# Order of SyncE's queue before the out projection, and who makes the mixer's heads, tails and diagonals

## The edit

Heads and tails of the convolutions (three columns each) are copied by ScalarE beside its own copies, and PSUM banks are given back by ScalarE alone. The diagonal matrices of the mLSTM's convolution are made on the host and loaded through GpSimd's queue, one load of 128 x 1,024 values for each unit and pass, where VectorE made them. In SyncE's queue, the stores of the values and of small states come first; the first load of X goes behind the fourth store, the second behind the eighth, the others after all stores have landed; the store of `C32` stays last.

```diff
@@ tensor_program
-                e.wait_ge(DVE.sem, DVE.at("diag", q, u, j))
+                e.wait_ge(in_dg.sem, in_dg.at(q, u))
-   columns(..., *((ACT, "x", 0, u, j, ti) if ti < 2 else (DVE, "rtail", 0, u, j)))
+   columns(..., ACT, "x", 0, u, j, ti)
...
@@ scalar_program, copy_x (copy_u alike, with ub and mtail)
                 if ti == 0:
...
+                    e.wait_ge(DVE.sem, DVE.at("const") if q == 0 else DVE.at("tails"))
+                    e.activation(xrb[:, j, 1:4], rtail[:, 2 * u + j, :], AF.Copy).then_inc(ACT.sem, ACT.up("head_x", q, u, j))
...
+                if ti == 2:
+                    e.wait_ge(ACT.sem, ACT.at("head_x", q, u, j))
+                    t = e.activation(rtail[:, 2 * u + j, :], PS[:, b, n - 3:n], AF.Copy)
                 t.then_inc(ACT.sem, ACT.up("x", q, u, j, ti))
@@ vector_program: tail_x, tail_u, head, diagonals and their calls go
-                if j == 0:
-                    e.wait_ge(ACT.sem, ACT.at("x", q, u, j, 2))
+                e.wait_ge(ACT.sem, ACT.at("x", q, u, j, 2))
...
+            e.wait_ge(ACT.sem, ACT.at("u", 0, 3, 1, 2))
             for t in (hcar[:, :], rtail[:, :, :], mtail[:, :, :]):
                 e.tensor_scalar(t, t, maskc[:, 0:1], None, op0=ALU.mult).then_inc(DVE.sem, DVE.up())
+            DVE.note("tails")
@@ gpsimd_program
+            def load_diagonals(q, u):
+                if u > 0:
+                    e.wait_ge(PE.sem, PE.at("uc", q, u - 1, 1, 1))
+                elif q == 0:
+                    e.wait_ge(DVE.sem, DVE.at("xn", 0, 15))
+                else:
+                    e.wait_ge(PE.sem, PE.at("uc", 0, 3, 1, 1))
+                    e.wait_ge(DVE.sem, DVE.at("hS"))
+                e.dma_start(out=diag[:, :, :, :], in_=dg_d[u]).then_inc(in_dg.sem, in_dg.up(q, u, by=16))
+            DIAG_BEFORE = {4: (0, 0)}       # then ahead of the loads of v of u = 1, 2, 3 in both passes,
+            DIAG_BEFORE[HI[("o", 0)]] = (1, 0)
...
@@ sync_program
-            e.wait_ge(PE.sem, PE.at("xn1 end"))
-            for i in range(2):
-                e.dma_start(out=X[:, i * 4:i * 4 + 4, :], ...)
-            e.wait_ge(DVE.sem, DVE.at("mn2"))
-            e.dma_start(out=X[:, 12:16, :], ...)
             e.dma_start(out=oph_d, in_=hcar[:, :])...
+            e.wait_ge(ACT.sem, ACT.at("u", 1, 3, 1, 2))
             e.dma_start(out=oprc_d, in_=rtail[:, :, :])...
...
             for m in range(8):
                 e.wait_ge(DVE.sem, DVE.at("mv", m))
                 e.dma_start(out=omv_d[:, m * 256:(m + 1) * 256]..., in_=ost2[m % 2][:, :, :])...
+                if m == 3:
+                    e.wait_ge(PE.sem, PE.at("xn1 end"))
+                    load_X(0)
+            load_X(1)
             for t in out_mem:
                 e.wait_ge(t.sem, t.at("end"))
-            e.dma_start(out=X[:, 8:12, :], ...)
+            load_X(2)
+            load_X(3)
             e.wait_ge(DVE.sem, DVE.at("Cout", 3))
             e.dma_start(out=opC_d, in_=C32[:, :, :, :])...
```

More of the change, by code:

```diff
@@ L119, in build_program @@
     m01_d = DI("mask01", [128, 128])
+    dg_d = DI("conv_diag", [4, 128, 2, 4, 128])
     w_in_d = DI("w_in", [20, 128, 16, 256])
@@ L166, in build_program @@
         in_const, in_lw, in_wqk, in_wT = tally("in_const"), tally("in_lw"), tally("in_wqk"), tally("in_wT")
-        in_g = tally("in_g")
+        in_g, in_dg = tally("in_g"), tally("in_dg")
         in_h = [tally("in_h%d" % i) for i in range(4)]
@@ L579, in tensor_program @@
             gb = [take_in(acc0, ("g", 0, ti), ACT, "g", 0, ti) for ti in range(3)]
-            xb = [take_in(acc0, ("x", 0, 0, 0, ti), *((ACT, "x", 0, 0, 0, ti) if ti < 2 else (DVE, "rtail", 0, 0, 0))) for ti in range(3)]
+            xb = [take_in(acc0, ("x", 0, 0, 0, ti), ACT, "x", 0, 0, 0, ti) for ti in range(3)]
             for c in range(16):
@@ L595, in tensor_program @@
                     if u > 0 or j > 0:
-                        columns(acc0, "x", (0, u, j, ti), slot, xn0, j, ti, *((ACT, "x", 0, u, j, ti) if ti < 2 else (DVE, "rtail", 0, u, j)))
+                        columns(acc0, "x", (0, u, j, ti), slot, xn0, j, ti, ACT, "x", 0, u, j, ti)
                     if s == 5:
@@ L602, in tensor_program @@
                     j, ti = divmod(s - 6, 3)
-                    columns(acc0, "u", (0, u, j, ti), slot, xn0, j, ti, *((ACT, "u", 0, u, j, ti) if ti < 2 else (DVE, "mtail", 0, u, j)))
+                    columns(acc0, "u", (0, u, j, ti), slot, xn0, j, ti, ACT, "u", 0, u, j, ti)
                     if s == 11:
@@ L800, in tensor_program @@
                     j, ti = divmod(s, 3)
-                    columns(acc, "x", (1, u, j, ti), slot, xn1, j, ti, *((ACT, "x", 1, u, j, ti) if ti < 2 else (DVE, "rtail", 1, u, j)))
+                    columns(acc, "x", (1, u, j, ti), slot, xn1, j, ti, ACT, "x", 1, u, j, ti)
                     if s == 5:
@@ L807, in tensor_program @@
                     j, ti = divmod(s - 6, 3)
-                    columns(acc, "u", (1, u, j, ti), slot, xn1, j, ti, *((ACT, "u", 1, u, j, ti) if ti < 2 else (DVE, "mtail", 1, u, j)))
+                    columns(acc, "u", (1, u, j, ti), slot, xn1, j, ti, ACT, "u", 1, u, j, ti)
                     if s == 11:
@@ L1137, in copy_u @@
                         e.wait_ge(PE.sem, PE.at("uc", *((q, u - 1, j, 1) if u > 0 else (0, 3, j, 1))))
+                    e.activation(ub[:, j, 1:4], mtail[:, 2 * u + j, :], AF.Copy).then_inc(ACT.sem, ACT.up("head_u", q, u, j))
                 t = e.activation(ub[:, j, 4 + t0:4 + t0 + n], PS[:, b, 0:n], AF.Copy)
@@ L1140, in copy_u @@
                     t = e.activation(uS[:, 2 * u + j, :], PS[:, b, n:n + NS], AF.Copy)
+                if ti == 2:
+                    e.wait_ge(ACT.sem, ACT.at("head_u", q, u, j))
+                    t = e.activation(mtail[:, 2 * u + j, :], PS[:, b, n - 3:n], AF.Copy)
                 t.then_inc(ACT.sem, ACT.up("u", q, u, j, ti))
@@ L1592, in conv @@
                 step()
[L1594 to L1620, removed]
             def lru_state(q, cg):
@@ L1681, in pass0_slot @@
                 if s == 2:
-                    tail_x(acc0, 0, u, 0)
                     conv(acc0, 0, u, 0)
@@ L1685, in pass0_slot @@
                     first_states(u - 1)
-                if s == 5:
-                    tail_x(acc0, 0, u, 1)
                 if (u, s) == (0, 5):
@@ L1692, in pass0_slot @@
                     conv(acc0, 0, u, 1)
[L1693 to L1700, removed]
                 if s == 11:
@@ L1958, in mixer_slot @@
                     if s == 2:
-                        tail_x(acc, 1, u, 0)
                         conv(acc, 1, u, 0)
-                    if s == 5:
-                        tail_x(acc, 1, u, 1)
                     if s == 7:
@@ L1966, in mixer_slot @@
                         conv(acc, 1, u, 1)
[L1967 to L1972, removed]
                     if s == 10:
                         lru_sum(2 * u)
-                    if s == 11:
-                        tail_u(acc, 1, u, 1)
                     if s == 15:
@@ L2250, in load_C @@
                 e.dma_start(out=Cst[tok % 2][:, :, :], in_=sC_d[tok]).then_inc(in_C[tok % 2].sem, in_C[tok % 2].up(tok, by=16))
+            def load_diagonals(q, u):
[8 more added lines that the diff above has]
+            DIAG_BEFORE = {4: (0, 0)}
+            for u in range(4):
+                if u > 0:
+                    DIAG_BEFORE[HI[("v", 0, u)]] = (0, u)
+                    DIAG_BEFORE[HI[("v", 1, u)]] = (1, u)
+            DIAG_BEFORE[HI[("o", 0)]] = (1, 0)
             e.dma_start(out=wgb[:, :, :], in_=w_g_d).then_inc(in_g.sem, in_g.up(by=16))
@@ L2267, in gpsimd_program @@
             for i in range(4, NF):
+                if i in DIAG_BEFORE:
+                    load_diagonals(*DIAG_BEFORE[i])
                 for tok in C_BEFORE.get(at[i], ()):
@@ L2365, in sync_program @@
             in_mem2.note()
-            e.wait_ge(PE.sem, PE.at("xn1 end"))
-            for i in range(2):
-                e.dma_start(out=X[:, i * 4:i * 4 + 4, :], in_=xT_d[:, i * 4:i * 4 + 4, :]).then_inc(in_X[i].sem, in_X[i].up(by=16))
-                in_X[i].note()
-            e.wait_ge(DVE.sem, DVE.at("mn2"))
-            e.dma_start(out=X[:, 12:16, :], in_=xT_d[:, 12:16, :]).then_inc(in_X[3].sem, in_X[3].up(by=16))
-            in_X[3].note()
             e.dma_start(out=oph_d, in_=hcar[:, :]).then_inc(out_state.sem, out_state.up(by=16))
+            e.wait_ge(ACT.sem, ACT.at("u", 1, 3, 1, 2))
             e.dma_start(out=oprc_d, in_=rtail[:, :, :]).then_inc(out_state.sem, out_state.up(by=16))
@@ L2376, in sync_program, with load_X @@
             e.dma_start(out=opm_d, in_=gcar[:, 2:3]).then_inc(out_state.sem, out_state.up(by=16))
+            def load_X(i):
+                e.dma_start(out=X[:, i * 4:i * 4 + 4, :], in_=xT_d[:, i * 4:i * 4 + 4, :]).then_inc(in_X[i].sem, in_X[i].up(by=16))
+                in_X[i].note()
             for m in range(8):
@@ L2379, in sync_program @@
```

(12 more changed lines are left out.)

## The computation

```python
def causal_conv(x, buf, w, b):          # buf: the last 3 inputs
    xp = concatenate([buf, x], axis=1)
    for j in range(4): y = y + w[j] * xp[:, j:j + T]
    return y, xp[:, -3:]

def mixer(h, ...):
    z = h @ w['w_in']
    xr, gr, u, v, og, ig_pre, fg_pre = ...        # columns of z
    xc, rg_conv_new = causal_conv(xr, rg_conv, w['conv_rnn_w'], ...)
    hs, rg_h_new = rglru(xc, ...)
    uc, ml_conv_new = causal_conv(u, ml_conv, w['conv_ml_w'], ...)
    q, k = heads of silu(uc) @ ml_wq, ml_wk
    hm, C_new, n_new, m_new = mlstm_chunkwise(q, k, v, ...)
    y = concatenate([y_rnn, y_ml]) @ w['w_out']

def mem_kv(mem, w):
    mn = rmsnorm(mem, w['g_mem'])
    return mn @ w['w_mk'], mn @ w['w_mv']

x += mixer(rmsnorm(x)); x += cross_attn(rmsnorm(x), mk, mv)
x += relu(rmsnorm(x) @ w_up)**2 @ w_down
```

## Baseline

| | before |
|---|---|
| time, median of 3 runs | 2410.59 us (2410.37 to 2457.24) |
| the profiled execution's own time | 2427.08 us |
| its span on the slowest core (6) | 2425.5 us |
| spans of the eight cores | 2385.4 to 2425.5 us |
| TensorE matmul busy | 2090.6 us (86%) |
| VectorE busy | 958.7 us (40%) |
| ScalarE busy | 647.8 us (27%) |

### One profiled run, no edit

One profiled execution on the slowest core, in us unless ns is written; L12 is line 12 of the kernel. 1 busy time (PEld: TensorE's weight loads), 2 busy tenths in 40 slices (PEclk: granted clock), 3 DMA queues, 4 the chain that ended last, 5 costly groups with the idle time before them and its releaser, 6 DMA issues.

```text
span 2425.5 us, 37364 instructions; the slowest of 8 cores (2385.4 to 2425.5 us)
## 1 busy us (share of the span) xinstructions
PE 2090.6 (86%) x14332; PEld 1387.3 (57%) x14360; DVE 958.7 (40%) x1743; ACT 647.8 (27%) x1113; POOL 108.1 (4%) x198
## 2 busy tenths in 40 slices
PE   0867888797878846999885799999999999999997
PEld 0545566565655534666552366666666666666664
DVE  3834554425344523663321133333332323332255
ACT  3446435454444521231111133210120012002221
POOL 1000000000000000000001000000000000000000
PEclk9988899899989877999988899999999999999999
DMA  9464667454323297534789944566666666665523
GB/s 224 92 133 117 153 152 126 87 96 79 70 44 64 51 227 171 91 71 88 139 147 168 159 83 95 116 135 133 127 141 126 142 128 139 128 127 115 109 74 104
DMA packets 70959, 289.31 MB, mean 119 GB/s; under 512 B 13166, under 2 KB 26606, under 8 KB 47362
## 3 DMA queue, kind: packets, MB, share of 16 engines
q0 software_dynamic: 33440, 189.46, 45.2%
q1 hardware_dynamic: 37346, 97.45, 13.6%
HBM read 445.42 MB, written 31.18 MB: 196 GB/s over the span
## 4 chain that ended last, share of the span: by engine, by line
PE 70%; DMA 11%; DVE 9%; ACT 5%; issue 4%; SPq 0%; DVEq 0%; ACTq 0%; POOLq 0%
PE ps L1032 19%; PE ps L1051 14%; PE ps L468 8%; PE ps L864 5%; PE ps L883 5%; PE ps L1018 5%; PE ps L1072 5%; DMA stg<-xT 3%; PE ps L476 2%; DMA o_mv<-ost 2%; DVE xc L1584 2%; DMA hs<-cv 2%; DMA X<-xpT 1%; DVE xc L1629 1%; PE ps L530 1%
## 5 line engine op out<-in xcount | busy, mean ns | idle before, releaser
L1032 PE MATMUL ps<-hq,hs 128*128 128x347 bf16 (+1 forms) x3072 | 462.1, 315 | 0.0
L468 PE MATMUL ps<-xn,hs 128*128 128x347 bf16 (+1 forms) x2256 | 378.4, 330 | 43.1 <-DVE rtail L1603 15.8
L1032 PEld LDWEIGHTS ps<-hq,hs 128*128 128x128 bf16 x3072 | 303.2, 99 | 157.9
L1051 PE MATMUL ps<-hG,hs 128*128 128x347 bf16 (+1 forms) x2304 | 340.3, 311 | 0.0
L468 PEld LDWEIGHTS ps<-xn,hs 128*128 128x128 bf16 x2256 | 230.1, 103 | 174.8 <-issue 48.1
L1051 PEld LDWEIGHTS ps<-hG,hs 128*128 128x128 bf16 x2304 | 225.3, 98 | 114.5
L1493 ACT ACTIVATE hG<-tmp 128x347 bf16<-128x347 f32 (+1 forms) x192 | 94.5, 493 | 701.8 <-DVE tmp L2194 701.8
L2194 DVE SCALAR_TENSOR_TENSOR tmp<-ps,nsum 128x347 f32<-128x347 f32 (+1 forms) x192 | 99.4, 518 | 319.5 <-PE ps L1032 312.7
L2208 DVE TENSOR_TENSOR X<-X,ps 128x347 f32<-128x347 f32 x144 | 74.2, 515 | 228.1 <-PE ps L1051 228.1
L883 PE MATMUL ps<-hq,hs 128*128 128x347 bf16 (+1 forms) x768 | 120.2, 321 | 13.0 <-DMA hs<-w_cq 10.1
L476 PE MATMUL ps<-hs,xn 128*128 128x256 bf16 x1024 | 117.7, 275 | 5.2 <-DVE mtail L1610 2.4
(11 more groups left out here) (377 smaller groups left out, 2124.3 us busy)
## 6 DMA issues: line engine op xcount, KB each, us to landing
hs<-w_in POOLq DMA_DIRECT2D x32, 1024.0 KB, 8.8
hs<-w_up POOLq DMA_DIRECT2D x32, 1024.0 KB, 10.4
hs<-w_down POOLq DMA_DIRECT2D x28, 1024.0 KB, 10.6
stg<-xT SPq DMA_DIRECT2D x32, 520.0 KB, 4.8
hs<-ck POOLq DMA_DIRECT2D x16, 1024.0 KB, 10.3
hs<-cv POOLq DMA_DIRECT2D x16, 1024.0 KB, 20.0
Ut<-s_C SPq DMA_DIRECT2D x32, 512.0 KB, 4.8
o_sC<-Ut SPq DMA_DIRECT2D x32, 512.0 KB, 8.4
```

The costliest lines, as they stand in the source:

```text
L468: t = e.matmul(PS[:, b, 0:n], slot[:, c, j * 128:(j + 1) * 128], xn_[:, c, t0:t0 + n], start=c == 0, stop=c == 15)
L1032: t = e.matmul(PS[:, b, 0:n], slot[:, c, j * 128:(j + 1) * 128], hq[:, c, t0:t0 + n], start=c == 0, stop=c == 15)
L1051: t = e.matmul(PS[:, b, 0:n], slot[:, c, j * 128:(j + 1) * 128], hG[:, c, t0:t0 + n], start=c == 0, stop=c == 15)
```

## Forecast, written ahead of the run

TensorE was taken to set the kernel's pace, so the change pays only where TensorE waits. From 2411 us, 18 gained in the mixer's passes and 0 net around the queue gave 2393 us, range 2368 to 2422.

## On the chip

The kernel now needs 1.1% less time.

| | before | after |
|---|---|---|
| time, median of the runs of this comparison | 2433.91 us (2410.37 to 2716.93) | 2387.06 us (2383.8 to 2389.2) |
| ratio, after to before | | 0.9892, 95% interval 0.9869 to 0.9915 |
| span of the profiled execution, slowest core | 2425.5 us | 2387.7 us (its own time 2389.2) |
| spans of the eight cores | 2385.4 to 2425.5 us | 2367.4 to 2387.7 us |

The median of before is raised by executions that were disturbed on one die, which the ratio leaves out; against 2411 us the ratio is a gain of 26 us. The change is faster by 1.1%, clear of its interval and within 2%.

A forecast was written before the change was run, and what follows sets the result against it.

The forecast's parts named there:

- the two places: The mixer's two passes, 18 us gained, and the stage of memory's values with SyncE's queue, net near 0.
- Two terms inside the queue's place: Last value block at about 926 us, not 948, a gain of 22; VectorE's out projection start 4 us later.
- Waits for tails and diagonals: Mixer's two passes: TensorE waited 15.8 and 9.7 us for tails, 6.4 for diagonals; 18 of 31.9 counted as gained.
- The diagonals, counted like the tails: Mixer's passes: 6.4 us of TensorE's waits for diagonals, inside the 31.9 us of which 18 was counted as gained.
- With the stores ahead the long wait goes: Stage of memory's values: VectorE's 31.97 us wait for the first store goes; last value block at about 926, not 948.
- The state's store lands: Before the out projection: behind three loads of X at 9.1 to 15 us each, landing at 958 to 976, middle 967.
- Net of the queue near 0: Values' stage and start of the out projection together: near 0, from -10 to +10 us.

## Looking back

### Why the prediction was right

The prediction was 2393 us, 18 less than before, in a range of 2368 to 2422, and no change beyond 2%. Measured were 2387 us and a ratio of 0.9892, which is 26 us less. The time, the direction and the split between the two places (the mixer's passes, and the queue around memory's values) were right. Two terms inside the queue's place were mis-sized, one each way, and that they cancelled was luck.

**The main cause: who gives a PSUM bank back.** A PSUM bank is where TensorE's products land, and in this kernel's ring TensorE takes a bank again once its last reader is done. The convolutions keep the last three columns of each group as a tail. VectorE copied them out of the bank in which TensorE had accumulated the group's last tile, in the order of its program, behind a scan and a convolution of 1,024 columns. This is VectorE before the change, on core 6 in the second pass (start, duration, instruction):

```profile
454.29 2.35 DVE L1629 TENSOR_TENSOR_SCAN xc<-aa,hcar,ii 128x1024 f32<-128x1024 f32 x1
...
460.29 2.67 DVE L1584 SCALAR_TENSOR_TENSOR xc<-xrb,prm,xc 128x1024 f32<-128x1024 bf16 x2
463.42 1.28 DVE L1584 SCALAR_TENSOR_TENSOR xc<-xrb,prm,xc 128x1024 f32<-128x1024 bf16 x1 [0.46 <-DVE xc L1584]
464.87 0.69 DVE L1591 CAST xcb<-xc 128x1024 bf16<-128x1024 f32 x1 [0.17 <-DVE xc L1584]
...
466.08 0.16 DVE L1610 COPY mtail<-ps 128x3 f32<-128x3 f32 x1
```

And TensorE beside it, which needed the bank:

```profile
455.70 1.04 PE L664 MATMUL ps<-wkT,wqT 128*128 128x256 bf16 x8
466.39 1.87 PE L664 MATMUL ps<-wkT,wqT 128*128 128x256 bf16 x8 [9.65 <-DVE mtail L1610]
```

A copy of 0.16 us, behind VectorE's other work, held TensorE for 9.65 us. After the change ScalarE makes it right behind its own copy from the same bank (core 0):

```profile
448.21 0.45 ACT L1145 ACTIVATE ub<-ps 128x330 bf16<-128x330 f32 x1 [2.40 <-PE ps L469]
448.55 0.17 ACT L1150 ACTIVATE mtail<-ps 128x3 f32<-128x3 f32 x1
```

On every core the wait of 9.7 us went away whole and the 4.6 to 4.8 us for the other tails fell to 0.3. Averaged over the cores the second pass went from 504.2 to 487.4 us, and both passes together from 807.2 to 786.8. With the edits to the mixer alone, and the stores and loads in their old order, the kernel took 0.9887 of before (0.9851 to 0.9923), the whole gain; with heads and tails by ScalarE alone it took 0.9922 (0.9896 to 0.9948).

Point by point:

- **Waits for tails and diagonals, 31.9 us in the named rows, of which 18 would be gained, as some of it returns at the next thing that VectorE or a load delivers.** Right in size and in kind: both passes together became 20.4 us shorter, and 18.4 with the edits to the mixer alone. Where it returns was not said. In the second pass little returned: all of TensorE's idle time fell from 87.8 us to 75.3, where 14.4 us of waits for tails had gone. In the first pass TensorE had waited 14.2 us for tails and 16.0 for diagonals, averaged over the cores, and these waits went, but those for `vS`, another small copy that VectorE makes out of a PSUM bank, rose from 4.9 us to 21.8 and those for ScalarE's `ub` from 2.7 to 10.3. The longest, 13.8 us on core 0, ended with a copy of 0.19 us that stood in VectorE's program behind the steps of `xn1`, some of which waited for their loads of x. All of TensorE's idle time in the first pass went from 60.4 us only to 58.4.
- **The diagonals, counted like the tails.** They gained nothing that is shown: loading them, alone, gave 0.9991 (0.9978 to 1.0005), and both passes together took 809.1 us against 807.2. With heads and tails by ScalarE alone they took 790.3, so the tails carry what was gained.
- **"With the stores ahead the long wait goes", and the last of the eight value blocks comes 22 us earlier.** The mis-sized term: the stage from the first to the last block became 9.6 us shorter. The wait of 32 us for one store went, but shorter ones came in its place, and VectorE waited 41.8 us for stores in the stage where it had waited 45.4. The other 6.0 us are VectorE's waits for TensorE, which fell from 7.1 us to 1.1. The loads of X were not what made a store slow by themselves. The prediction named the weights that arrive meanwhile, but gave the stores too little time among them: the weights held 88.8% of the DMA engines' time, and a store of 256 KB took 19.6 us, where the last one, with no weights beside it, took 2.6 us.
- **The state's store lands 32 to 50 us after the last block, middle 41.** Right in kind and too large: VectorE's first step of the out projection came 25.9 us after the last block, against 17.5 before. On core 0 TensorE filled its banks for 7.5 us meanwhile, as the prediction had it (about 7), and then stood still for 6.5 us. The loads of X took 10.0 to 19.5 us each but overlapped, where they had been added up. (The store's own time, put at 5 us, had been about 7 before: issued at 955.8, and VectorE went on at 963.0.) With the state's store put ahead of those loads, this way took 14.2 us; that kernel's ratio was the same 0.9892 (0.9856 to 0.9929), so a gain in time is not shown for it.
- **Net of the queue near 0, from -10 to +10.** Right, though by two errors that cancelled: 22 forecast against 9.6 gained and, with the start 4 us later than before, 26 forecast against 8.4 lost. The new order of the queue alone, with the mixer as before, gave 0.9994 (0.9967 to 1.0022), 10.2 us gained and 9.2 us lost.

### What to carry to other kernels

Let the engine that already empties a PSUM bank do every read of that bank, small ones above all: an instruction of 0.16 us can cost as much as the queue ahead of it on the engine that executes it, and TensorE pays when the ring comes round. Look for all of them: here the copy to `vS` stayed with VectorE, and TensorE waited for it in the first pass instead of for the tails. Before reordering a DMA queue, list what stands behind every transfer that is moved, and who waits for it: what leaves the head of the queue comes back in front of the next store that someone awaits. And look at the other queues' share of the DMA engines first, since a store with nothing ahead of it in its own queue still shares them.

### What the runs showed of the hardware that was not expected

- A store of 256 KB in rows of 1 KB took 19.6 us in the median while the weights' queue had 88.8% of the DMA engines' time, with no load of its own queue ahead of it, and 2.6 us when no weights were arriving. Its own packets took 0.077 x 33 us x 16 / 767 = 0.05 us each.
- After the last value block, three loads of X of 2 MB each and the state's store of 1 MB were through within 25 us of the first load's issue (919.4 to 944.0 us on core 0, with 309 GB/s moved), while earlier, with weights arriving, the core moved 159 to 204 GB/s. The rows below are from one table: stretch, its length, busy time of TensorE, its weight loads, VectorE, ScalarE and GpSimd, granted clock, DMA share, GB/s.

```profile
851.00:884.00 33.00, 19.81 (x157) 16.25 (x155) 7.76 (x15) 7.78 (x21) 2.64 (x5) 0.84 0.97 159
884.00:919.00 35.00, 19.57 (x141) 15.24 (x141) 9.52 (x20) 6.32 (x20) 1.58 (x3) 0.74 0.95 204
919.00:944.00 25.00, 12.97 (x70) 8.20 (x70) 5.63 (x12) 5.12 (x7) 0.00 (x0) 0.70 0.85 309
```

- The first pass differs by up to 23 us from core to core in one execution of one kernel (294.6 to 317.4 us with the state's store first), which is more than most of what was tested here. Means over the cores show a stage's change where the slowest core's span does not.
